# GpSimd's side work in a transformer layer's FFN placed behind VectorE's product of the group before

**Trace summary.** One profiled execution on the slowest core, in us unless ns is written; L12 is line 12 of the kernel. 1 busy time (PEld: TensorE's weight loads), 2 busy tenths in 40 slices (PEclk: granted clock), 3 DMA queues, 4 the chain that ended last, 5 costly groups with the idle time before them and its releaser, 6 DMA issues.

```text
span 2391.7 us, 45573 instructions; the slowest of 8 cores (2370.4 to 2391.7 us)
## 1 busy us (share of the span) xinstructions
PE 2140.2 (89%) x14006; PEld 1050.9 (44%) x14006; DVE 1384.6 (58%) x2346; ACT 1405.9 (59%) x2318; POOL 626.8 (26%) x757
## 2 busy tenths in 40 slices
PE   5779779997799989999899999999999999998888
PEld 2434335443344434444454444544445444553333
DVE  4455873668626784358824587255772456712484
ACT  4445443654536656467674687656878468883451
POOL 2222560127301371113601055010450102400031
PEclk9879999999999999999999999999999999999999
DMA  9968858478773765635446343563434633334234
GB/s 192 192 175 176 144 100 200 137 155 179 157 211 107 195 176 149 198 96 171 121 140 178 124 142 108 147 185 111 135 105 138 187 102 109 109 103 150 77 127 132
DMA packets 133720, 349.31 MB, mean 146 GB/s; under 512 B 15472, under 2 KB 22384, under 8 KB 133104
## 3 DMA queue, kind: packets, MB, share of 16 engines
q1 hardware_dynamic: 114560, 287.77, 39.2%
q0 software_dynamic: 18928, 58.63, 15.7%
HBM read 354.50 MB, written 48.76 MB: 169 GB/s over the span
## 4 chain that ended last, share of the span: by engine, by line
PE 50%; DVE 14%; issue 13%; POOL 9%; ACT 6%; DMA 5%; SPq 1%; DVEq 0%; POOLq 0%; ACTq 0%
PE dd L767 16%; PE dd L1150 11%; PE dd L1085 6%; POOL SCR L747 5%; PE dd L910 5%; DVE SCR L1660 4%; DVE SCR L1663 3%; PE dd L1106 3%; PE dd L962 3%; DMA kept_d<-WR 2%; DVE HT L1482 2%; ACT PT L1383 1%; POOL SCR L744 1%; POOL SCR L686 1%; POOL SCR L637 1%
## 5 line engine op out<-in xcount | busy, mean ns | idle before, releaser
L767 PE MATMUL dd<-HT,WR 128*128 128x512 bf16 x3216 | 757.0, 383 | 75.0 <-DVE SCR L1663 62.6
L767 PEld LDWEIGHTS dd<-HT,WR 128*128 128x128 bf16 x3216 | 300.8, 99 | 445.3 <-issue 138.1
L1383 ACT ACTIVATE PT<-dd 128x1024 bf16<-128x1024 f32 (+2 forms) x387 | 366.2, 961 | 127.3 <-PE dd L1085 84.8
L1150 PE MATMUL dd<-SCR,WR 128*128 128x512 bf16 x1320 | 321.2, 382 | 6.1 <-DVE SCR L1663 3.8
L1397 ACT ACTIVATE SCR<-dd,VEC 128x512 f32<-128x512 f32 x352 | 273.2, 777 | 68.1 <-PE dd L767 64.3
L1660 DVE SCALAR_TENSOR_TENSOR SCR<-dd,VEC,SCR 128x511 f32<-128x511 f32 x352 | 261.6, 743 | 79.4 <-ACT ZZ L1398 78.0
L1085 PE MATMUL dd<-QTA,KR 80*128 80x512 bf16 x896 | 271.3, 385 | 18.9 <-ACT SCR L1383 7.5
L1663 DVE SCALAR_TENSOR_TENSOR SCR<-dd,VEC,SCR 128x510 f32<-128x510 f32 x352 | 263.4, 748 | 38.2 <-DVE SCR L1660 1.8
L1219 ACT ACTIVATE SCR<-XT 128x512 bf16<-128x512 f32 x128 | 80.8, 631 | 286.1 <-DVE XT L1489 275.9
L637 POOL TENSOR_TENSOR SCR<-SCR 128x512 f32<-128x512 f32 x64 | 83.3, 1301 | 615.7 <-DVE SCR L1503 615.6
L1368 ACT ACTIVATE SCR<-SCR 128x512 f32<-128x512 f32 x176 | 111.7, 635 | 211.2 <-POOL SCR L744 210.4
(11 more groups left out here) (159 smaller groups left out, 2779.7 us busy)
## 6 DMA issues: line engine op xcount, KB each, us to landing
WR<-kept_d SPq DMA_DIRECT2D x207, 512.0 KB, 4.2
WR<-kept_d SPq DMA_DIRECT2D x88, 352.0 KB, 3.5
XS<-xT SPq DMA_DIRECT2D x112, 256.0 KB, 4.4
WR<-w_up POOLq DMA_DIRECT2D x39, 512.0 KB, 7.7
WR<-kept_d SPq DMA_DIRECT2D x73, 256.0 KB, 3.3
XT<-xT SPq DMA_DIRECT2D x64, 256.0 KB, 5.3
yT<-OST SPq DMA_DIRECT2D x64, 256.0 KB, 5.2
kept_d<-WR SPq DMA_DIRECT2D x25, 512.0 KB, 7.0
```

Of the source, the lines that this page charges most:

```text
L767: mm = pe.matmul(PSB[bank][:, 0:cols], wt[:, k, cc * 128:(cc + 1) * 128], src[:, k, 0:cols], start=(k == 0), stop=(k == KC - 1))
L1150: mm = pe.matmul(PSB[bank], wt[:, k % 11, :], ACTT[:, k, :], start=(k == 0), stop=(k == NC - 1))
L1383: act.activation(PT3[m % 3][:, 0:end], DD[m % 2][:, 0:end], AF.Exp, scale=0.125).then_inc(a_pt, 1)
```

**Starting point.**

| what | before |
|---|---|
| median of 3 runs | 2388.9 us (2386.35 to 2398.2) |
| the profiled execution, time / span of its slowest core (core 3) | 2392.74 us / 2391.7 us |
| busy: PE, DVE, ACT, POOL | 2140.2, 1384.6, 1405.9, 626.8 us |
| L747 POOL, gate times value, x176 | mean 1272 ns |
| L686 POOL, a sum, by form | mean 1112 and 1156 ns |
| L1701 DVE, product, x176 | mean 1040 ns; median 693, longest 2091 ns |
| L1701 in tile 0's stretch (250 to 390 us) | 29.23 us, 21 times |
| L1701 in the stretches of tiles 1 to 5 (530:680, 820:965, 1115:1250, 1400:1545, 1700:1850) | 27.15 (x20), 22.13 (x19), 18.75 (x17), 18.59 (x18), 16.91 (x17) us |
| L1701 in tile 6's stretch (2020 to 2160 us) | 9.62 us, 14 times |
| PE busy of 250:390, 530:680, 1700:1850 | 111.55 of 140, 120.63 of 150, 140.76 of 150 us |

**Reference program.**

```python
def _rms_norm(x, g):
    xf = x.astype(jnp.float32)
    y = xf * lax.rsqrt(jnp.mean(xf * xf, axis=-1, keepdims=True) + EPS)
    return (y * g.astype(jnp.float32)).astype(x.dtype)

def _pool_mixer(u, pool_w, pool_scale):      # windows 2, 4, 8, 16
    ...
        c = cs[..., sl]
        c_prev = jnp.pad(c, ((0, 0), (w, 0), (0, 0)))[:, :S]
        cnt = jnp.minimum(t + 1, w).astype(jnp.float32)
        outs.append((c - c_prev) / cnt[None, :, None] - uf[..., sl])
    ...

def _conv_ffn(h, w_up, conv_w, conv_b, w_down):
    up = h @ w_up
    ...
    up = lax.conv_general_dilated(up, rhs, window_strides=(1,), padding=[(CONV_WIDTH - 1, 0)],
                                  dimension_numbers=('NWC', 'WIO', 'NWC'),
                                  feature_group_count=C) + conv_b
    gate, val = up[..., :D_FF], up[..., D_FF:]
    return (jax.nn.silu(gate) * val) @ w_down

def reference(...):
        ...
        x = x + jnp.concatenate([pool, attn], axis=-1) @ w_out[l]
        ...
        x = x + _cross_attention(h, m, w_xq[l], w_xkv[l], xq_norm_g[l], xk_norm_g[l], w_xo[l])
        h = _rms_norm(x, norm_ffn_g[l])
        x = x + _conv_ffn(h, w_up[l], conv_w[l], conv_b[l], w_down[l])
```

**Modification.** In the common list a square moves from behind the value block of an odd group g to behind the product of g-1 in an even group g. From group 10 on, two steps of the sums stand together behind that product, where one stood behind each gate block and one behind each value block. GpSimd gets an instruction for that entry of the list: it waits until VectorE has made the product of g-1, then requests the next slab of w_up, which it had done right behind its own multiply. The count of squares, sums and requests stays.

```diff
--- before.py
+++ after.py
@@ -170,16 +170,19 @@
             order.append(("empty", e))
             if (kind, g) == ("u", 1) and i >= 0:
                 order += [("norm", c) for c in range(KC)]
-            if i >= 0 and (kind == "down" or kind in ("gate", "val") and g >= 10):
+            if i >= 0 and kind == "down":
                 one_of(sums)
             if kind == "gate" and g:
                 order.append(("act", g - 1))
+                if g % 2 == 0 and squares:
+                    order.append(("square", squares.pop(0)))
+                if i >= 0 and g >= 10:
+                    one_of(sums)
+                    one_of(sums)
             if kind == "sqs" and i >= 0:
                 norms = [1, 2, 3, 0, 0, 0, 0, 4, 5, 6, 7]
             if kind == "val":
                 order.append(("gated", g))
-                if g % 2 and squares:
-                    order.append(("square", squares.pop(0)))
             if (kind, g) == ("val", NC - 1):
                 order.append(("act", NC - 1))
     while m < len(units):
@@ -745,6 +748,8 @@
                         "p (v g) t -> p g v t", v=2)[:, m], op=ALU.add).then_inc(g_carry, 1)
                     pool.wait_ge(g_carry, NC * i + m + 1)
                     pool.tensor_tensor(VL[m % 3], GA[m % 3], VL[m % 3], op=ALU.mult).then_inc(g_mul, 1)
+                elif what == "act":
+                    pool.wait_ge(v_act, NC * i + m + 1)
                     refill("up", i, m)
                 elif what == "sum":
                     sums(i, *m)
```

**Outcome.** Change in run time: +0.71%.

With the change the kernel takes 2407.35 us (median of 5 runs, 2405.67 to 2413.41), against 2388.9 us before: ratio 1.0071, interval 1.0052 to 1.009, so it is slower by about 17 us. The forecast was 2394 us in a range of 2374 to 2410. The time lies within the range and the direction is right; the single value was 13 us too low, and the outcome, slower by over 0.5%, had been given 0.35, less than the 0.46 for a change within 0.5%.

What follows compares the result with a forecast made beforehand. A VectorE and GpSimd ring was taken to bound tiles 0 and 1, attention on TensorE mostly the later tiles. +7, -9 and +7 us gave +5 us on 2388.9: 2394 us, range 2374 to 2410.

Steps and rivals of the forecast that it cites:

- The shortened product: FFN groups: VectorE's product takes 2.06 us meeting a square, 0.69 us meeting none; after the change it meets no side work.
- The ring in tiles 0 and 1: Tiles 0 and 1: VectorE's product and taps, GpSimd's edge and multiply set the pace; square's group 5.45 to about 5.85 us.
- The sum for tiles 0 and 1: All FFN groups of tiles 0 and 1 together: the change costs +7 us.
- The pile: From group 10, even groups with a square and two sum steps take 7 to 8 us; eight groups 48.7 against some 47.
- Tiles 2 to 5: TensorE mostly full with attention: a third of 27 us of lengthened products gained, -9 us, against +7 us of ScalarE's waiting.
- the knock-on: Tiles 2 to 5: some further delay from ScalarE's later tanh and queued exponentials, counted within the +7 us.
- ScalarE behind a late edge: A later edge holds tanh and attention's exponentials: about 1 us in four heavy groups a tile, half felt, +7 us with further delay.
- The way to the other side: VectorE limits more than read: its whole 55 us of lengthened products come off, side work fits attention's gaps; then 2370 us.

**Why the prediction was right in direction, short in size, and met one of its sums by luck.**

The main cause of the outcome: the new wait puts all of GpSimd's side work, slab request included, between VectorE's product of group g-1 and GpSimd's edge and multiply of group g, which release the next product. In tiles 0 and 1, where TensorE waits on this ring, a square's group goes from 5.45 to 6.12 us although its product is 1.37 us shorter; in groups 10, 12, 14 and 16 it costs more still. The larger part is the request: put back alone, it takes the kernel from 1.0071 to 0.9981 of the time before, about 21 us. The other part is the pile of a square and two sum steps in groups 10, 12, 14 and 16: with no wait there as well, the time falls to 0.9927, another 13 us. With the wait in those four groups alone the kernel is at 1.0107. The places to which VectorE's pooled steps and the input loads moved cost something beside it: with them and no wait at all the kernel took 1.0040.

- **The shortened product.** The forecast said that a product that meets GpSimd's side work takes 2.06 us, one that does not 0.69 us, and that the change makes all alike. Right: the mean fell from 1040 to 690 ns, VectorE's busy time by 61 us. The Trainium skill, page "SBUF — State Buffer", section "Who interferes with whom", says that a VectorE instruction with two SBUF inputs contends with a GpSimd instruction that reads SBUF, and that the one that comes second is blocked, not slowed. The trace agrees on who meets whom: the product and the pooled step, both with two tensors in SBUF, are stretched to 2.05 and 1.74 us beside a square, and the taps, one input of which lies in PSUM, keep their 0.74 us. It does not agree on which of the two is held up: a product that starts at 279.80 is the longer one (2.05 us), though GpSimd's square starts only at 280.24 and its first pass keeps its 1.05 us; by the recorded starts the product came first.
- **The ring in tiles 0 and 1.** The forecast: a square's group goes from 5.45 to about 5.85 us, since the side work now starts only after the product. The mechanism is right and the term too small: 6.12 us, with the edge 4.40 us after the product's start instead of about 4.1. What was left out is that a request that waits for the product starts 0.6 us after the product's end (product to 266.23, request at 266.84), where a square behind the same wait starts 0.2 us after it (264.39, 264.61). In the ring the request thus costs 1.03 us, not its own 0.59. Against that the square's second pass took 1.27 us instead of the 1.48 that the forecast took from the kernel before.
- **The sum for tiles 0 and 1 was met by luck.** Forecast: about +7 us, some 3 of it below group 10 (+0.4 us, four times a tile) and some 3.5 from there on. Measured: +7.3 us, but as +0.7 below product 9, +7.8 from product 9 to 17 and -1.2 behind. Below group 10 only three groups of tile 0 lengthen; the first square is a single pass of 1.05 us, and its group shortens from 5.45 to 4.64 us. Too much there and too little at the pile cancelled.
- **The pile.** Forecast: 48.7 us for eight groups from 10 on against some 47, +1.8 us a tile. Measured from product 9 to 17: +4.6 us in tile 0 and +3.2 us in tile 1. The piled groups take 7.5, 7.8, 8.3 and 7.2 us in tile 0, where 7 to 8 were forecast. The request's term again in part: each holds one, and with the requests put back they take 6.45, 6.44, 7.31 and 6.43 us.
- **Tiles 2 to 5.** This is the step that failed. The forecast let a third of 27 us of lengthened products through as a gain and set 7 us of ScalarE's wait against it: -2 us. Measured: +4.1 us in their groups (-1.5 + 8.6 - 3.0). The gain comes only in groups without a pile, and where there is a pile the ring binds there too, attention or not: +8.6 us from group 9 to 17, of which 3.5 are there with the moved entries and no wait. With the requests put back, leaving out the four piled waits turned these groups from +7.5 to -4.4 us; so the loss was the pile itself, 12 us, where half of 16 us had been allowed and a gain counted beside it. That half is 8 us without the knock-on that the forecast named, and it was entered as 7.
- **ScalarE behind a late edge.** The forecast had it as half a loss. It is seen in the trace: in group 12 of tile 0 the edge comes at 294.05, the tanh waits for it 3.58 us, and the value block's first tap, next in ScalarE's order, starts only then. ScalarE after, core 3:

```profile
290.66 0.16 ACT L1403 ACTIVATE ZZ<-dd 128x2 f32<-128x2 f32 x1
...
294.40 0.63 ACT L1373 ACTIVATE SCR<-SCR 128x512 f32<-128x512 f32 x1 [3.58 <-POOL SCR L747]
294.94 0.76 ACT L1402 ACTIVATE SCR<-dd,VEC 128x512 f32<-128x512 f32 x1
```

  How much of the 12 us runs over ScalarE, how much over the product and how much over the clock was not separated.
- **TensorE's clock.** The forecast gave it no term. With the change the mean granted clock of the eight cores in the profile is 0.967, before 0.973, and the fall sits in groups 9 to 17 (0.934 to 0.878 in tiles 0 and 1), where TensorE idles before the late taps. TensorE was busy for 2141.4 us with the same matmuls, before 2130.1 (mean of six cores each, one execution); with the requests put back for 2129.8 us (six cores), and with the four piled waits gone as well for 2122.2 us (three cores of die 1). So a part of the loss arrives as slower matmuls behind the late groups. How much of the 17 us of the kernel that is stays open, since a matmul that ends before the ring does costs nothing.
- **The moved entries.** The forecast gave no price to VectorE's pooled steps in their new places. With the wait taken out and the places kept, the kernel took 1.0040 of the time before, about 10 us; 3.3 us of that is seen in the groups, the rest isn't explained. It is a term of the same size as what the whole wait adds to it (1.0040 to 1.0071, about 7 us), and the forecast put it at nothing.
- **The way to the other side** that the forecast named was that the whole 55 us of longer products come off while the side work fits the gaps. Part of that happens once request and pile are taken from behind the wait: the products of the four piled groups are long again, so 39 us of products come off (182.7 to 143.6 us, mean of the cores), and the kernel takes 0.9927, 17 us less.

**What to carry to other kernels.**

A wait that keeps two engines' instructions apart paid here where it made the next critical step later by less than the stretching that it saved. The stretching is 1.37 us of product. In a plain group GpSimd's edge starts 2.36 us after the product's start. A square alone behind the wait makes that 3.36 us, 1.00 later, and the group shrinks from 5.45 to 5.09 us; a request and a square make it 4.40 us, 2.04 later, and the group grows to 6.12 us. In the odd groups alone the wait gave 0.9974, in the piled ones alone 1.0107. Sum up the whole of an in-order engine's work behind the wait, small things like a DMA request with it, and make this comparison group by group; move what needn't wait (requests, here) ahead of the wait. Busy time saved on one engine says nothing until it is seen which wait grew: here 61 us less of VectorE's products came back as 65 us more of waiting for GpSimd's multiply. And where TensorE is made to idle, look at its granted clock in the groups behind.

**What the runs showed of the hardware that was not expected.**

- A slab request on GpSimd of 0.59 us costs 1.03 us when it stands behind a wait for another engine: it starts 0.61 us after the product's end, a square in the same place 0.22 us after it. Of the 0.61 us, 0.49 lie between the end of GpSimd's last semaphore wait (266.35) and the request's start (266.84); what fills them isn't shown. Right behind GpSimd's own multiply, in the kernel with the requests put back, it shows no such gap (multiply 262.31 to 263.59, request at 263.53).
- The request beside a running product doesn't lengthen it (request 263.53 to 264.12, product from 263.70, 0.69 us), where a square or a sum does (2.05 and 2.09 us).
- The stretching goes both ways: before the change the accumulating pass of the square takes 1.48 us when it starts (281.50) while a stretched product still runs (279.80 to 281.85), and with the change 1.27 us when it starts after the product, with VectorE's taps running beside it in either case.
